# A fourth buffer for streamed weights, in the room of a shared scratch tile

**Trace summary.** How to read it: one execution, slowest core, us unless ns; L and a number is a source line. 1 busy time by engine, 2 the same in 40 slices (tenths; PEclk the granted TensorE clock), 3 DMA queues, 4 the chain that set the end, 5 groups by cost and what they waited for, 6 DMA issues and landing times.

```text
span 2955.6 us, 38623 instructions
## 1 busy us (share of the span) xinstructions
PE 2290.4 (77%) x12482; PEld 858.2 (29%) x12482; DVE 1957.3 (66%) x4646; ACT 1217.5 (41%) x3570; POOL 1267.1 (43%) x1092
## 2 busy tenths in 40 slices
PE   7988999889998578667876687667866777666665
PEld 4563454323442125112421134112411233111111
DVE  1269979865589546865587557865687558855554
ACT  3245775543444333333433343344333343333333
POOL 0023333333334344554455444554455444545653
PEclk9998999889999679768886789768976788677666
DMA  6189999999999999999999999999999999999997
GB/s 251 57 316 361 405 424 377 401 420 389 425 398 379 424 426 426 427 427 425 426 426 425 425 418 426 427 426 412 426 426 424 414 420 426 427 414 427 427 426 313
DMA packets 173657, 1177.80 MB, mean 398 GB/s; under 512 B 19041, under 2 KB 20482, under 8 KB 41106
## 3 DMA queue, kind: packets, MB, share of 16 engines
q0 software_dynamic: 147456, 1073.81, 87.2%
q1 hardware_dynamic: 23986, 90.89, 7.9%
q10 hardware_dynamic: 2016, 10.64, 0.9%
HBM read 1164.78 MB, written 10.49 MB: 398 GB/s over the span
## 4 chain that ended last, share of the span: by engine, by line
DMA 46%; PE 29%; DVE 9%; issue 8%; ACT 5%; POOL 2%; SPq 0%; POOLq 0%; ACTq 0%; DVEq 0%
DMA rows<-in_peer_uv,idx_cur 44%; PE bank L905 11%; PE bank L566 9%; DVE rows L1616 4%; PE bank L853 3%; PE bank L829 3%; POOL rows L546 2%; ACT diag L1187 1%; ACT coef L1182 1%; DMA xrow<-in_x 1%; ACT acts L1180 1%; DVE topi L1489 1%; DVE h_ring L1598 1%; PE bank L870 0%; DMA stream<-in_peer_w_q 0%
## 5 line engine op out<-in xcount | busy, mean ns | idle before, releaser
L546 POOL DMA_INDIRECT rows<-in_peer_uv,idx_cur x1024 | 1237.0, 1208 | 1476.3 <-PE bank L905 1149.2
L905 PE MATMUL bank<-rows,diag 64*64 64x512 f32 x7864 | 1373.6, 783 | 593.0 <-ACT diag L1187 574.0
L1616 DVE SCALAR_TENSOR_TENSOR rows<-rows,xn_cur 128x1024 f32<-128x1024 f32 x1024 | 1251.2, 1223 | 764.9 <-DMA rows<-in_peer_uv,idx_cur 762.4
L1180 ACT ACTIVATE acts<-dots 128x1 f32<-128x1 f32 x1024 | 206.8, 202 | 1352.5 <-DVE rows L1616 1338.3
L905 PEld LDWEIGHTS bank<-rows,diag 64*64 64x64 f32 x7864 | 275.6, 158 | 1554.3 <-issue 1542.1
L1187 ACT ACTIVATE diag<-cst,coef 128x64 f32<-128x64 f32 x983 | 341.7, 348 | 99.2 <-PE bank L905 7.6
L1182 ACT ACTIVATE coef<-acts,g_cur 128x1 f32<-128x1 f32 x1024 | 301.4, 294 | 33.2
L853 PEld LDWEIGHTS bank<-xT_b,w_q 128*128 128x128 f32 x1280 | 154.0, 197 | 68.5 <-issue 60.4
L853 PE MATMUL bank<-xT_b,w_q 128*128 128x128 f32 x1280 | 169.4, 287 | 0.0
L529 POOL COPY idx_cur<-idx_next 128x16 uint32<-128x16 uint32 x64 | 29.9, 467 | 184.0 <-DVE idx_next L1567 183.7
L853 PE MATMUL bank<-xT_b,stream 128*128 128x128 f32 x768 | 95.8, 280 | 2.3 <-DMA stream<-in_peer_w_q 2.2
(11 more groups left out here) (233 smaller groups left out, 1773.1 us busy)
## 6 DMA issues: line engine op xcount, KB each, us to landing
stream<-in_peer_w_q SPq DMA_DIRECT2D x48, 512.0 KB, 7.8
rows<-in_peer_uv,idx_cur POOLq DMA_INDIRECT x1024, 14.6
stream<-in_w_out SPq DMA_DIRECT2D x24, 512.0 KB, 8.4
w_q<-in_peer_w_q SPq DMA_DIRECT2D x4, 2048.0 KB, 32.5
xrow<-in_x SPq DMA_DIRECT2D x8, 512.0 KB, 9.0
w_out<-in_w_out SPq DMA_DIRECT2D x1, 4096.0 KB, 28.1
h_ring<-in_x SPq DMA_DIRECT2D x7, 512.0 KB, 7.7
out_dram<-h_ring SPq DMA_DIRECT2D x7, 512.0 KB, 7.5
```

Source lines behind the costliest of these rows:

```text
L546: pool.indirect_dma_start(out=rows[:, n % RR, :], out_offset=None, in_=io["peer_uv"], in_offset=bass.IndirectOffsetOnAxis(ap=idx_cur[:, n: ...
L905: product = mm(o_ps[r][HALF * i:HALF * (i + 1), :], diag[toks, n % DR, :], rows[toks, n % RR, D + BANK * i:D + BANK * (i + 1)], start=(n = ...
L1180: A(acts[:, one], dots[:, one], ACT.Gelu).then_inc(sem["gelu"], 1)
L1616: V.scalar_tensor_tensor(rows[:, n % RR, 0:D], rows[:, n % RR, 0:D], 1.0, xn_cur[:], ALU.mult, ALU.mult, accum_out=dots[:, n:n + 1]).then_ ...
```

**Starting point.**

| what | value |
| --- | --- |
| median of 3 runs | 2955.12 us |
| the profiled execution, its span | 2957.6 us, 2955.6 us |
| TensorE, VectorE, ScalarE, GpSimd busy | 77%, 66%, 41%, 43% |
| DMA moved | 1177.80 MB, mean 398 GB/s |
| gathers' queue | 1073.81 MB, 87.2% of 16 engines' span |
| GpSimd's gathers waited for TensorE L905 | 1149.2 us |
| chain that ended last | DMA 46%, PE 29%, DVE 9%, issue 8%, ACT 5% |

**Computes.**

```python
def reference(x, ...):                       # x (1, 1024, 1024), 48 pads + 16 meta tokens in front
    h = h + token_mixers(rmsnorm(h, norm1), ...)   # GLA (4 heads) and RetNet (4 heads), then @ w_out
    h = h + peer(rmsnorm(h, norm2), ...)
    return rmsnorm(h, final_gain)[:, 64:]

# in token_mixers, the GLA group
o_gla = gla_chunked(q, k, v, log_a)
o_gla = o_gla * rsqrt(mean(o_gla * o_gla, -1) + EPS) * gla_gain     # head norm: its squares
o_gla = o_gla * silu(gg)

# peer, for each token: 8 heads, 2 x 128 keys, 16 of 256 candidates
q = xt @ w_q                                  # (t, 8, 2, 128)
s = einsum('thcd,hcnd->thcn', q, subkeys)
idx, g = top_k of the sums of two top_k, softmax
act = gelu(einsum('td,thkd->thk', xt, u[idx]))
out = einsum('thk,thkd->td', g * act, v[idx]) # 128 rows of u and v a token
```

**Patch.** The ring of streamed weights gets four buffers. The squares of the GLA head norm (`sq_g`) have no tile of their own any more but lie in that of the gated queries and keys (`gqk`), which have the same size. Two waits on ScalarE keep them apart: the copy into `gqk` waits for the reduction of the squares of the tile before, and the squares wait for the products that read `gqk`. Every use of `CHUNK_BUFS` follows: how many chunks are loaded at the start of a round, and which chunk's reading a load waits for.

```diff
-CHUNKS, CHUNK_BUFS = KC + HC + 2, 3
+CHUNKS, CHUNK_BUFS = KC + HC + 2, 4
...
-                        ("o_g", [P, PAIRS, 2, DV]), ("sq_g", [P, 512]), ("hstat_g", [P, 12]), ("hg_g", [P, DV]),
+                        ("o_g", [P, PAIRS, 2, DV]), ("hstat_g", [P, 12]), ("hg_g", [P, DV]),
                         ("mix_g", [P, M_GEND]), ("stat", [P, 4])):
         m["at_" + name] = g.offset
         m[name] = g.put(name, shape)
+    m["sq_g"] = Memory(nc, m["at_gqk"]).put("sq_g", [P, 512])
     m["stream"] = g.put("stream", [P, CHUNK_BUFS, D])
...
             act.wait_ge(sem["gqk_ps"], t + 1)
             if not meta:
                 act.wait_ge(sem["gqkk"], t)
+            if t > 1:
+                act.wait_ge(sem["hss_g"], t - 1)
             A(gqk[:, q:], bank[1][:, q:], ACT.Copy).then_inc(sem["gqk"], 1)
...
             if not meta:
                 act.wait_ge(sem["o_g"], 2 * t)
-                if t > 1:
-                    act.wait_ge(sem["hss_g"], t - 1)
+                act.wait_ge(sem["gqkk"], t + 1)
                 A(sq_g[:], o_gf, ACT.Square).then_inc(sem["sq_g"], 1)
```

**Estimate beforehand.** The prediction took TensorE's chunk stalls to delay the first indices, with gathers behind them filling 97% and more of the DMA engines to the end. 2955.1 - 3.2 = 2951.9 us, range 2948.5 to 2955.3 us.

**Effect.** The edit hardly moved the run time (-0.17%).

The kernel with four buffers takes 2949.99 us (median of 19 runs, 2946.49 to 2955.57), the kernel before 2955.12 us (19 runs, 2952.15 to 2958.69). The ratio is 0.9983, with a 95% interval of 0.9977 to 0.9989: 5.1 us faster, or 3.3 to 6.8 us by the interval. The predicted time was 2951.9 us.

What follows compares the result with a forecast made beforehand.

Steps and rivals of the forecast that it cites:

- Three buffers leave a load too little time, four leave enough: Before tile 0: a 4.38 us load against 3.5 to 4 us of work with three buffers, some 5.3 us with four.
- What the start gains, the end keeps: Stalls before tile 0 delay the first indices; gathers behind keep DMA 97% or more busy, so everything moves forward, about 3.2 us.
- the chain to the first indices and gathers: Ahead of tile 0: TensorE's stalls for query and output chunks lie on the path to the first indices, with gathers behind.
- Nothing to gain in tiles 0 and 1: During the first two tiles TensorE hardly waits for a chunk, so the fourth buffer buys nothing there.
- The new waits and the shared tile are free: ScalarE: the reduction starts 17.5 us before the copy needing it; the squares' wait is met one third of a mixing tile earlier.
- The 512 KB more at the start and in front of tile 0's first gathers eat the gain: Strongest way to slower: about 1.3 us at each place and a worse order of gathers and chunks, 2957 us; no own chance.
- The size, "3.8 us off at most, about 3.2 likely": Whole kernel: gain from removing TensorE's chunk waits in the first 960 us, at most 3.8 us, likely about 3.2 us.
- the listed waits of TensorE, 2.2 and 1.6 us: First 960 us: TensorE waits 2.2 us for query chunks and 1.6 us for output chunks, nearly all of which goes.
- a wait beside tile 0's work: One of TensorE's chunk waits was said to fall beside tile 0's own work, a reason for about 3.2 rather than 3.8 us.

**Why the prediction was right on the place and too small on the size.**

The main cause is shown. The kernel with a fourth buffer is 5.1 us faster (2955.12 to 2949.99 us, ratio 0.9983, 0.9977 to 0.9989) since TensorE no longer stops for streamed weights in the stretch before tile 0, where it is the engine that everything waits for. With the fourth buffer in that round alone the kernel took 2949.78 us against 2955.70 us of the kernel before beside it: the whole gain. With the fourth buffer only in the rounds of tiles 0 and 1 it took 2956.84 us (ratio 1.0006, 0.9997 to 1.0015): none. With only two buffers ahead of tile 0 it took 2971.50 us.

Point by point:

- Three buffers leave a load too little time, four leave enough: right. A load took 4.38 us beside 3.5 to 4 us of work on the other two chunks. With four buffers TensorE waits once, for 0.2 us, behind a load that took 5.31 us, about the three chunks' work (5.2 us).
- What the start gains, the end keeps: right. Tile 0, the first tile of experts, starts at 184.3 instead of 189.2 us. With two buffers in the first round both its start (21.5 us) and the median (21.7 us) move by the same amount against four. The way there was said less exactly, as the chain to the first indices and gathers: the first gather starts only 3.4 us earlier (179.1 instead of 182.5 us), and 17.8 us later with two buffers than with four. The end moved as the start of tile 0's work did, which also needs the later queries.
- Nothing to gain in tiles 0 and 1: right, within the interval above. The profile lists no wait of TensorE for a chunk there in the kernel before (185 to 960 us).
- The new waits and the shared tile are free: right as far as it can be measured. With them and three buffers the kernel took 2955.88 us against 2955.70 us (0.9996 to 1.0014). The copy that waits comes 17 us after the start of what it waits for, and the squares come 25 us or more after the products that they wait for; that is nearly half of a mixing tile, where the prediction had a third.
- The 512 KB more at the start and in front of tile 0's first gathers eat the gain: this way to a slower kernel did not come about. The chunks of the next round are asked for from 195.3 us on, 16 us behind the first gather and so beside the gathers, not in front of them. With four buffers in the first round alone, so without a fourth chunk there, the kernel took 2949.78 us, and with it 2949.99 us. The extra chunk at the start goes with the gain in both.
- The size, "3.8 us off at most, about 3.2 likely": wrong, and this is the step that failed. I took the listed waits of TensorE, 2.2 and 1.6 us, as an upper bound of what the stalls cost, and took something off for a wait beside tile 0's work, though all of them lie ahead of tile 0, which starts at 189.2 us. They are a lower bound: the stops in that stretch cost 6.1 us. The medians alone would not settle this, as their interval of 3.3 to 6.8 us includes 3.8 us; the traces do. The measured time is still inside the stated range of 2948.5 to 2955.3 us, which was wide against what this step missed.

What the stops cost can be measured, since tile 0's start hangs on one event. ScalarE copies the last queries as soon as TensorE has done the last query chunk, and tile 0 starts 7.98 or 7.99 us later in all six traces: 181.24 and 189.22 us before, 176.27 and 184.25 us after, and likewise 175.70, 182.13, 182.72 and 197.20 us in the four other runs. From TensorE's first matmul on an output chunk to that copy it takes 52.9 us where no stop is listed (four buffers in the first round alone: 122.78 to 175.70 us). The kernel before takes 59.0 us (122.25 to 181.24 us), which is 6.1 us more, and the kernel after 53.4 us (122.85 to 176.27 us), 0.5 us more. So 5.6 us go; the stretch began 0.6 us later in the profiled execution after, which leaves the 5.0 us by which tile 0 starts earlier.

The 6.1 us have three parts. The listed waits are 3.8 us, at 6 stops. Each stop costs 0.26 us more, together 1.6 us: 0.16 us by which the record of the last matmul reaches past the next one's would-be start, and 0.10 us by which the first matmul behind the stop is longer. The last 0.6 us I put down to stops too short to be listed: three groups of chunks took 0.15, 0.35 and 0.14 us longer than such groups do without a stop inside. The largest is the first of these rows, 48 matmuls in 5.97 us:

```profile
153.09 5.97 PE L853 MATMUL bank<-xT_b,stream 128*128 128x128 f32 x48 [0.78 <-DMA stream<-in_peer_w_q]
159.59 2.05 PE L853 MATMUL bank<-xT_b,stream 128*128 128x128 f32 x16 [0.53 <-DMA stream<-in_peer_w_q]
```

Where 48 matmuls run through up to a stop they take 5.62 us (the run with three buffers in the first round and four later, at 173.72 us):

```profile
173.72 5.62 PE L856 MATMUL bank<-xT_b,stream 128*128 128x128 f32 x48
180.04 2.05 PE L856 MATMUL bank<-xT_b,stream 128*128 128x128 f32 x16 [0.70 <-DMA stream<-in_peer_w_q]
```

The same sum holds elsewhere. With two buffers ahead of tile 0, 19 stops with 14.7 us listed cost 19.9 us; 14.7 + 19 x 0.26 = 19.6 us. In the two other runs with three buffers there (the one just named, and the one with the shared tile and three buffers everywhere) 8 stops each with 4.0 and 3.9 us listed cost 6.6 and 7.0 us, so tile 0 started at 190.1 and 190.7 us. The Trainium skill, page "Perfetto Trace Analysis", section "Tensor Engine Instruction (MATMUL, LD_WEIGHTS)", says that the end of a matmul in the profile is estimated and not observed. The Trainium skill, page "TensorE: Matmul & The Clock Gate", section "Step-by-step: what each phase is for", says that back-to-back matmuls hide their drain and an isolated one can't. The 0.26 us at each stop agree with both in kind; how much of them is drain no run here shows.

A wait for keys stands under another name, and it cost nothing. In the kernel before, the timeline of TensorE has this:

```profile
181.93 2.02 PE L870 MATMUL bank<-stream,cand 128*128 128x128 f32 x16 [0.73 <-ACT cand L1121]
```

These are the scores with the second half of the keys. In the kernel after they start at 176.07 us, before the copy of the last queries (176.27 us), so they did not have to wait for that copy:

```profile
176.07 2.01 PE L871 MATMUL bank<-stream,cand 128*128 128x128 f32 x16
```

Before, their keys were asked for at 177.52 us, and with 4.4 us for a load that makes 181.9 us; after, at 170.90 us. That this wait was one for the keys is read from the two traces; no run changed the keys' load alone. It is not on the way to tile 0, for ScalarE copies these scores only at 183.28 us, behind other work of its own (the copy of the last queries, a table load of 1.28 us and an exponent):

```profile
181.24 0.60 ACT L1121 ACTIVATE cand<-bank 128x512 f32<-128x512 f32 x1 [8.11 <-PE bank L853]
181.85 1.28 ACT L1134 ACT_TABLE_LOAD   x1
183.15 0.23 ACT L1134 ACTIVATE ex<-ex 128x32 f32<-128x32 f32 x1
183.28 1.30 ACT L1125 ACTIVATE cand<-bank 128x512 f32<-128x512 f32 x2
```

After, the scores started 0.20 us ahead of the copy of the last queries, before 0.69 us behind it, and the 7.98 us from that copy to tile 0 are the same.

What stays open: the profiled executions are 8.5 us apart at the end, 3.4 us more than the medians. From tile 0's start to the end they take 2766.4 us before and 2762.8 us after, but 2763.6, 2765.1, 2763.1 and 2764.9 us in the runs with the fourth buffer in the first round alone, with it in tiles 0 and 1 alone, with three buffers everywhere, and with two in the first round. That is scatter in no order of the ring, and no part of the gain is put there.

**What to carry to other kernels.**

For a ring of buffers compare one load, with its neighbours in flight, with the work on all buffers but one: 4.4 us against 2 x 1.8 us stalls, against 3 x 1.8 us hardly does. Add buffers for the stretch where the reader of the ring is the bottleneck, here some 60 us of 2955, and expect nothing where each chunk has several us to land. Take the listed waits of TensorE as a lower bound and count the stops. Check a wait put down to an engine that may long have been done against the time at which the DMA must have landed, and before it goes into a sum, look whether what follows was held up by something else anyway.

**What the runs showed of the hardware that I had not expected.**

- A stop of TensorE costs 0.26 us more than the idle time that the profile lists for it: 2.05 against 14.29 / 8 = 1.79 us for 16 matmuls of 128x128, and 1.98 against 13.75 / 8 = 1.72 us for four of 128x512 (the run with four buffers in the first round alone ran 32 of them in 13.75 us, from start to start). The first matmul behind a stop accounts for 0.10 us of it (0.38 against 0.28 us, and 0.70 against 0.59 us).
- A load of 512 KB from SyncE took 3.4 us in the median when the ring had two buffers (one run), 4.3 or 4.4 us with three (three runs), 4.4 or 4.5 us with four (two runs). The Trainium skill, page "DMA: Bandwidth & Descriptors", section "Anatomy of one DMA — SWDGE (gpsimd) path", gives about 2.0 us plus the bytes at 436 GB/s for a transfer issued by GpSimd; an estimate from it is 3.2 us for these 512 KB. The 3.1 us shortest and 3.4 us median of the two-buffer ring agree, though SyncE issued them.
